# Retention, output projection and experts of a hybrid layer as one program block, with the output projection's first products inside the last retention tile

### What does this kernel compute?

```python
D_MODEL, SEQ, CHUNK, N_MEM = 1024, 1024, 64, 256

def reference(x, mem, positions, ...):
    mem_n = rms_norm(mem, mem_norm_g)
    xn = rms_norm(h, mix_norm_g)                       # h = x
    proj = xn @ w_in
    qa, ka, va, qb, kb, vb, gb, qc = jnp.split(proj, splits, axis=-1)
    out_a = merge_heads(chunked_relpos_attention(qah, kah, split_heads(va, A_HEADS), rel_bias))
    ret = head_group_norm(chunkwise_retention(qbh, kbh, vbh), ret_gn_g)
    out_b = (jax.nn.silu(gb.astype(jnp.float32)) * ret).astype(h.dtype)
    out_c = memory_cross_attention(qc, mem_n, w_mem_kv, qn_c, kn_c)
    h = h + jnp.concatenate([out_a, out_b, out_c], axis=-1) @ w_out
    hn = rms_norm(h, ffn_norm_g).reshape(b * s, d)
    h = h + hierarchical_moe(hn, ...)                  # top-1 of 4 groups, top-2 of its 8 experts
    return h
```

### Which lines change?

The block of B/C now also holds O and E, and the clearing of semaphores with its barrier stands between A and B/C instead (the semaphores shared by A and B/C are kept). The output weights get a place of their own, are loaded in pairs in the first four retention tiles, and are split by ScalarE and VectorE during retention tiles 2 to 7. Mixed tiles 0 and 1 are turned on TensorE in the last two retention tiles. In the last retention tile TensorE does 11 of the 16 product steps (three matmuls each) of the first output tile between the steps of the retention, into the two banks that the projections and the transposes used, and the other 5 behind it; the state update of the last tile, which nothing reads, is left out. The loads of the routing constants stand behind the store of the last mixed tile. Expert buffers have other addresses.

```diff
-    def reuse_sems(self):
...
+    def reuse_sems(self, kept):
...
+        self.nc.clear_and_free_semaphores(self.sems[kept:])
         self.nc.all_engine_barrier()
...
+        self.sems = self.sems[:kept]
     def psum(self, name, banks=1):
         return self.ctx.enter_context(self.nc.psum_tensor(name, [P, 512 * banks], F32))
...
+class Mixer:
...
+    B = 2
+    def __init__(self, c, d, base, high, low_x, ident, xTh, xTl, x_place):
+        nc, KB = c.nc, 1024
+        at = lambda name, shape, offset, dt=F32: nc.alloc_sbuf_tensor_at("o_" + name, shape, dt, offset=offset)
+        self.d, self.ident, self.mTh, self.mTl = d, ident, xTh, xTl
+        self.raw, self.wl = at("w_raw", [P, KD, D], base), at("wl", [P, KD, D], base, F32R)
+        places = [base + 32 * KB + 4 * KB * k for k in range(4)] + [low_x, low_x + 4 * KB] + [high, high + 4 * KB]
+        self.wh = [at(f"wh{k}", [P, D], places[k], F32R) for k in range(KD)]
+        self.m = [at("m0", [P, D], x_place), at("m1", [P, D], high + 8 * KB)]
...
+        s_ = lambda name: c.sem("o_" + name)
+        self.m_in, self.x_in, self.h_out, self.hn_out = ([s_(f"{n}{b}") for b in range(self.B)] for n in ("m_in", "x_in", "h_out", "hn_out"))
+        self.xt_done, self.xt_hi, self.xt_lo, self.ht_done = map(s_, ("xt_done", "xt_hi", "xt_lo", "ht_done"))
+        self.y_done, self.h_done, self.hn_done = map(s_, ("y_done", "h_done", "hn_done"))
...
+        self.XT, self.Y = c.bank2[0], c.bank2[1]
+        self.FIRST = (c.bank[1], c.bank[0])
...
+    def load_w(self, sp, k):
+        sp.dma_start(self.raw[:, k, :], rows(self.d["w_out"], KD)[:, k, :]).then_inc(self.w_in[k // 2], 16)
+    def load_m(self, sp, t, stored):
+        sp.wait_ge(stored, 16 * (t + 1))
+        if t >= self.B:
+            sp.wait_ge(self.xt_done, t - self.B + 1)
+        sp.dma_start(self.m[t % self.B][:], self.d["mix"][t * P:(t + 1) * P, :]).then_inc(self.m_in[t % self.B], 16)
...
+    def split_hi(self, act, k):
+        act.wait_ge(self.w_in[k // 2], 32)
+        act.activation(self.wh[k][:], self.raw[:, k, :], ACT.Copy).then_inc(self.w_hi, 1)
+    def split_lo(self, dve, k):
+        dve.wait_ge(self.w_hi, k + 1)
+        dve.tensor_tensor(self.wl[:, k, :], self.raw[:, k, :], self.wh[k][:].bitcast(F32), ALU.subtract).then_inc(self.w_lo, 1)
+    def turn(self, pe, t):
+        pe.wait_ge(self.m_in[t % self.B], self.loads(t))
+        if t:
+            pe.wait_ge(self.xt_lo, t)
+        xs = self.m[t % self.B][:].rearrange("p (m k) -> p k m", k=KD)
+        for k in range(KD):
+            mm = pe.transpose(self.XT[:, k * P:(k + 1) * P], xs[:, k, :], self.ident[:])
+        mm.then_inc(self.xt_done, 1)
+    def turned_hi(self, act, t):
+        act.wait_ge(self.xt_done, t + 1)
+        if t >= self.B:
+            act.wait_ge(self.y_done, 2 * (t - self.B + 1))
+        act.activation(self.mTh[:, t % self.B, :], self.XT[:], ACT.Copy).then_inc(self.xt_hi, 1)
+    def turned_lo(self, dve, t):
+        dve.wait_ge(self.xt_hi, t + 1)
+        dve.tensor_tensor(self.mTl[:, t % self.B, :], self.XT[:], self.mTh[:, t % self.B, :].bitcast(F32), ALU.subtract).then_inc(self.xt_lo, 1)
+    def sums(self, t, half):
+        return self.Y[:, 512 * half:512 * half + 512] if t else self.FIRST[half][:]
+    def products(self, pe, t, half, ks=range(KD)):
+        cols = slice(512 * half, 512 * half + 512)
+        for k in ks:
+            if t == 0 and half == 0:
+                pe.wait_ge(self.w_lo, k + 1)
+            m = slice(k * P, (k + 1) * P)
+            mm = product(pe, self.sums(t, half), (self.mTh[:, t % self.B, m], self.mTl[:, t % self.B, m]),
+                         (self.wh[k][:, cols], self.wl[:, k, cols]), k == 0, k == KD - 1)
+        if ks[-1] == KD - 1:
+            mm.then_inc(self.y_done, 1)
+    def residual(self, dve, t, half):
+        b = t % self.B
+        dve.wait_ge(self.y_done, 2 * t + half + 1)
+        if half == 0:
+            dve.wait_ge(self.x_in[b], self.loads(t))
+            if t >= self.B:
+                dve.wait_ge(self.h_out[b], self.loads(t - self.B))
+                dve.wait_ge(self.hn_done, t - self.B + 1)
+                dve.wait_ge(self.ht_done, t - self.B + 1)
+        cols = slice(512 * half, 512 * half + 512)
+        dve.tensor_tensor(self.h[:, b, cols], self.sums(t, half), self.x[:, b, cols], ALU.add).then_inc(self.h_done, 1)
...
-                sp.dma_start(w_out_row(raw, t), rows(d["w_out"], KD)[:, t, :]).then_inc(w_out_in, 16)
+                for k in range(2 * t, min(2 * t + 2, KD)):
+                    M.load_w(sp, k)
...
+                if t == LAST - 1:
+                    sp.wait_ge(ssx_done, NT)
+                    M.load_m(sp, 0, mix_out)
+                    pj.wait_full(sp, LAST, QC)
+                    M.load_m(sp, 1, mix_out)
+                    M.load_x(sp, 0)
+                    M.load_x(sp, 1)
+                    M.load_m(sp, 2, mix_out)
                 sp.wait_ge(mix_done, 2 * t + 2)
                 sp.dma_start(d["mix"][t * P:(t + 1) * P, AW:D], mixt[:]).then_inc(mix_out, 16)
-            sp.wait_ge(w_out_in, 16 * KD)
...
+                if t == LAST - 1:
+                    act.wait_ge(xt_lo, NT)
+                    M.split_hi(act, 4)
+                    M.split_hi(act, 5)
...
+                if 4 <= t + 2 < 8:
+                    M.split_hi(act, t - 2)
+                if t >= LAST - 1:
+                    M.turned_hi(act, t - (LAST - 1))
...
                     sum_squares(t + 2)
+                if t == LAST - 1:
+                    M.split_hi(act, 6)
+                    M.split_hi(act, 7)
         @block.tensor
...
                     project(t + 1, QK)
+                else:
+                    pj.wait_hi(pe, LAST, QC)
+                    pe.wait_ge(M.xt_lo, 1)
+                    M.products(pe, 0, 0, range(5))
...
                 mm.then_inc(sb_done, 1)
+                if t == LAST:
+                    M.products(pe, 0, 0, range(5, 6))
                 tr.wait_free(pe, t, QCT)
...
                 if t + 1 < NT:
                     project(t + 1, VG)
+                else:
+                    M.products(pe, 0, 0, range(6, KD))
+                    M.products(pe, 0, 1, range(3))
                 pe.wait_ge(exp_done, CH * (t + 1))
                 pe.wait_ge(sm_done, t + 1)
...
                 mm.then_inc(pt_done, 1)
+                if t >= LAST - 1:
+                    M.turn(pe, t - (LAST - 1))
...
-                tr.wait_before(pe, t, U, False)
-                for p in range(BH // 2):
-                    cols = slice(p * P, (p + 1) * P)
-                    mm = pe.matmul(TR[:, cols], qkr[:, BW + p * P:BW + (p + 1) * P], v[:, t % 2, cols], start=True, stop=True)
-                mm.then_inc(tr.full, 1)
                 if t + 1 < NT:
+                    tr.wait_before(pe, t, U, False)
+                    for p in range(BH // 2):
+                        cols = slice(p * P, (p + 1) * P)
+                        mm = pe.matmul(TR[:, cols], qkr[:, BW + p * P:BW + (p + 1) * P], v[:, t % 2, cols], start=True, stop=True)
+                    mm.then_inc(tr.full, 1)
...
                                        stop=b == MT - 1, skip_group_check=True)
                 mm.then_inc(o_done, 1)
+            M.products(pe, 0, 1, range(3, KD))
...
+                if t == LAST:
+                    M.split_lo(dve, 6)
                 dve.wait_ge(rc_done, t + 1)
                 dve.tensor_tensor(heads(qcn[:]), heads(qc[:]), wide(rc[:], HD), ALU.mult).then_inc(qcn_done, 1)
-                if t:
+                if t == LAST:
+                    norm(t - 1)
+                    M.split_lo(dve, 7)
+                elif t:
                     norm(t - 1)
                     finish(t - 1)
                 tr.wait_full(dve, t, QCT)
                 dve.tensor_scalar(qTC[:], tiles(TR[:, 0:CW]), gqc8[:], None, ALU.mult).then_inc(tr.lo, 1)
+                if t == LAST:
+                    finish(t - 1)
...
+                if t == LAST:
+                    break
+                if 3 <= t < 6:
+                    M.split_lo(dve, t - 3)
+                if t == LAST - 1:
+                    for k in (3, 4, 5):
+                        M.split_lo(dve, k)
+                    M.turned_lo(dve, 0)
...
-                if t + 1 < NT:
...
-            finish(NT - 1)
-def phase_o(c, d, block, o_, st, ids, btab, ptab, routed, ids_in, planned, X, E):
+                rotate(t + 1)
+            M.residual(dve, 0, 0)
+            M.turned_lo(dve, 1)
+            center(LAST)
+            M.residual(dve, 0, 1)
+            cent_sums(LAST)
+            norm(LAST)
+            finish(LAST)
...
-            load_m(0)
-            sp.dma_start(ident[:], d["ident"]).then_inc(ident_in, 16)
             sp.dma_start(wr[:, :, 0:NG], rows(d["w_router_group"], KD)).then_inc(wr_in, 16)
             sp.dma_start(wr[:, :, NG:NLG], rows(d["w_router_expert"], KD)).then_inc(wr_in, 16)
```

(170 more changed lines are left out.)

32 lines of the change are left out of this document (10 added, 22 removed).

### What did one profiled run look like?

The page is one execution under the profiler, slowest core; times in us unless marked ns, Lnnn a source line. Parts: engine busy times, 40 slices in busy tenths (PEclk is TensorE's granted clock), DMA queues, the critical chain, the costliest instruction groups (busy, mean ns, idle before and its releaser), DMA issues.

```text
span 1322.2 us, 18074 instructions
## 1 busy us (share of the span) xinstructions
PE 1183.9 (90%) x6152; PEld 996.6 (75%) x6152; DVE 873.5 (66%) x1088; ACT 720.4 (54%) x840; POOL 355.7 (27%) x373
## 2 busy tenths in 40 slices
PE   5799999987899997599937999999999999999994
PEld 4688888876788876488836888877787778777873
DVE  5456555665344553446576988888888888888881
ACT  5355554556333331222235777777777777777772
POOL 0422211201242341111121432333233323333331
PEclk9999999998899996699968999999999999999997
DMA  7211110352122210365416999999999999999972
GB/s 272 80 41 41 40 41 25 92 227 65 64 82 70 72 49 24 122 217 197 175 60 255 384 370 371 363 358 366 361 356 352 360 365 355 360 361 366 354 257 76
DMA packets 60945, 279.32 MB, mean 211 GB/s; under 512 B 15184, under 2 KB 16992, under 8 KB 36320
## 3 DMA queue, kind: packets, MB, share of 16 engines
q1 hardware_dynamic: 51168, 261.85, 52.4%
q0 software_dynamic: 9728, 16.82, 5.1%
HBM read 265.75 MB, written 29.65 MB: 223 GB/s over the span
## 4 chain that ended last, share of the span: by engine, by line
DMA 27%; PE 16%; DVE 8%; issue 4%; ACT 3%; POOL 0%; SPq 0%; POOLq 0%; DVEq 0%; ACTq 0%
DMA weights_raw<-w_gate_dram 25%; DVE expert_l L1827 5%; PE pair L98 4%; PE pair L99 4%; PE pair L100 4%; DVE e_xtl L2047 3%; ACT e_xth L1945 2%; PE pair L1560 1%; PE bank L1595 1%; DMA e_xg<-hn_dram,row_ids 1%; PE pair L1992 0%; POOL row_dram L1493 0%; DMA row_dram<-o_pair,o_dest 0%; DMA e_ident<-ident_dram 0%; DMA row_ids<-row_dram 0%
## 5 line engine op out<-in xcount | busy, mean ns | idle before, releaser
L1827 DVE TENSOR_TENSOR expert_l<-weights_raw,expert_h 128x2048 fp32r<-128x2048 f32 x192 | 428.9, 2284 | 19.4 <-ACT expert_h L1823 19.3
L1823 ACT ACTIVATE expert_h<-weights_raw 128x2048 fp32r<-128x2048 f32 x192 | 366.2, 1914 | 137.3 <-DMA weights_raw<-w_gate_dram 81.3
L98 PE MATMUL pair<-expert_h,e_xth 128*128 128x512 f32 x512 | 206.9, 404 | 25.0 <-DVE e_xtl L2047 25.0
L99 PE MATMUL pair<-expert_l,e_xth 128*128 128x512 f32 x512 | 201.6, 394 | 0.0
L100 PE MATMUL pair<-expert_h,e_xtl 128*128 128x512 f32 x512 | 201.5, 394 | 0.0
L98 PEld LDWEIGHTS pair<-expert_h,e_xth 128*128 128x128 f32 x512 | 97.3, 190 | 53.9 <-issue 29.6
L1921 POOL DMA_INDIRECT out_dram<-e_y,e_ix_y x32 | 98.5, 3078 | 137.0 <-ACT e_y L1955 135.9
L100 PEld LDWEIGHTS pair<-expert_h,e_xtl 128*128 128x128 f32 x512 | 96.8, 189 | 22.0
L99 PEld LDWEIGHTS pair<-expert_l,e_xth 128*128 128x128 f32 x512 | 97.0, 189 | 18.6
L98 PE MATMUL pair<-expert_h,e_hth 128*128 128x512 f32 x256 | 103.0, 402 | 1.9 <-DVE e_htl L2051 1.9
L100 PE MATMUL pair<-expert_h,e_htl 128*128 128x512 f32 x256 | 101.0, 394 | 0.0
(11 more groups left out here) (294 smaller groups left out, 2397.0 us busy)
## 6 DMA issues: line engine op xcount, KB each, us to landing
weights_raw<-w_gate_dram SPq DMA_DIRECT2D x64, 1024.0 KB, 12.6
weights_raw<-w_up_dram SPq DMA_DIRECT2D x64, 1024.0 KB, 12.9
weights_raw<-w_down_dram SPq DMA_DIRECT2D x64, 1024.0 KB, 12.9
a_raw<-w_in_dram SPq DMA_DIRECT2D x8, 768.0 KB, 11.3
b_raw<-w_in_dram SPq DMA_DIRECT2D x8, 640.0 KB, 11.9
a_xt<-x_turned_dram SPq DMA_DIRECT2D x8, 512.0 KB, 3.3
a_x<-x_dram SPq DMA_DIRECT2D x8, 512.0 KB, 4.2
b_xt<-x_turned_dram SPq DMA_DIRECT2D x8, 512.0 KB, 3.4
```

The costliest lines, as they stand in the source:

```text
L98: pe.matmul(out, ah, bh, start=first, stop=False, skip_group_check=True)
L99: pe.matmul(out, ah, bl, start=False, stop=False, skip_group_check=True)
L1823: act.activation(self.part(self.h, j), self.part(self.raw, j), ACT.Copy).then_inc(self.hi[j], 1)
L1827: eng.tensor_tensor(self.part(self.l, j), self.part(self.raw, j), self.part(self.h, j).bitcast(F32), ALU.subtract).then_inc(self.lo[j], 1)
```

### How fast was the old version?

| | |
|---|---|
| time, median of 3 runs | 1324.27 us (1319.71 to 1324.79) |
| time of the profiled execution | 1323.94 us |
| its span | 1322.2 us |
| TensorE busy | 1183.9 us, 90% |
| VectorE busy | 873.5 us, 66% |
| ScalarE busy | 720.4 us, 54% |
| GpSimd busy | 355.7 us, 27% |
| mean granted TensorE clock | 0.953 |

### Did it help?

The kernel now needs 1.2% less time.

The changed kernel takes 1308.12 us at the median (1304.06 to 1308.87, 4 runs) against 1324.53 us (1319.71 to 1325.26, 4 runs, one more than in the table above): a ratio of 0.9877, 95% interval 0.9846 to 0.9909. That is 16.4 us less, by medians; 1299 was forecast, and 1308 lies just above the range. Run again later it took 1307.9 us (1307.25 to 1308.94). The profiled execution shown here is the fastest of the four, 1304.06 us with a span of 1302.2, so the two traces differ by 20.0 us; 1.8 of these were there before the change acts, at the end of the attention stage, whose last store is issued at 310.76 instead of 312.55 us.

What follows compares the result with a forecast made beforehand. The prediction took a serial passage between blocks, not any engine's work, as the bound. Its terms, 27 + 2 - 2 - 1 - 1 = 25 us less, gave 1299 us, range 1293 to 1307.

Steps and rivals of the forecast that it cites:

- the serial passage: From last retention products (531.7 us) to output loop (563.0): no engine's work bounds it; loop begins at 536, 27 us less.
- a faster retention: Last retention tile: filled with 33 output matmuls, it may keep the clock at 0.94 instead of 0.58, 2 us more gain.
- the clearing: Semaphore clearing with its barrier, moved to the start of the retention: costs about 2 us.
- the splits: Output weight splits in the retention: they delay the dense tile before the last, costing about 1 us.
- the constants: Routing constants, issued only after the last store: VectorE waits for them ahead of its next tile, costing up to 1 us.
- the products left over: Directly behind the last retention tile: the other 15 of the first output tile's 48 matmuls take about 4 us.
- the loop behind is TensorE's own chain and shifts as a whole: Output loop behind the first output tile: should move earlier as a whole, and the experts with it; no separate size.
- The way to a slower kernel: Half-clock products stretch the last tile, splits six before, clearing costs a late split: 35 us delays, 1334 us; slower 0.02.

### Why was the prediction wrong?

**The main cause of the outcome: about 29 us were gained up to the output loop, and 11 of them were lost again in it, most of these in a wait of 7.2 us at its start.** The change takes away the block boundary between the retention and the output stage, and puts 33 of the 48 matmuls of the first output tile inside the last retention tile. In the two traces the turn of mixed tile 2, with which the loop begins, came at 532.4 us instead of 562.9; 1.8 us of that arose in the attention stage, which the change does not touch (its last store is issued at 310.8 us in this trace and between 312.55 and 312.94 in the other six). From this turn to the next, TensorE needed 14.4 us before and 22.1 us after, because it waited 7.2 us for the load of mixed tile 3. From there to the last tile's logits it needed 91.1 us before and 94.6 us after. The rest of the kernel, to the end, took the same time within a microsecond. Loading tile 3 ahead and finishing the retention's last columns before the residual, with nothing else changed, brought the kernel from 1308.1 to 1297.8 us, near the forecast of 1299. That it comes so near is in part luck, as the terms missed both ways: 25.6 us for the serial passage where 27 were put, 4 for a faster retention where 2 were, 0.9 for the clearing where 2 were, nothing left of the splits and the constants where 1 each was put, and 1.6 us lost in the loop where nothing was put. That is 27.1 us, against 25.

**Right: the serial passage was the bound, and its removal the gain.** Before, 31.2 us lay between the last retention product (531.7) and the turn of tile 2 (562.9); after, 5.6 us (526.8 to 532.4). That is 25.6 us less, where the forecast had 27. With its terms for the clock, the clearing and the splits the forecast put the start of the loop 26 us earlier; it was 28.7 once the attention stage's 1.8 are taken off.

**Right, but too small: the clock in the last retention tile.** The forecast took 2 us for a denser tile. From the first split of the retention stage to its last product it was 216.6 us before and 212.6 after, 4 us less. Nearly all of it is the last tile: 20.4 us instead of 23.8, with the granted clock at 0.94 of 2.4 GHz instead of 0.58. A part may be the state update that this tile now leaves out. But with the products taken out again, and the state update still out, the tile took 25.5 us at a clock of 0.60, and the kernel was 8.5 us slower than the one that has the products and, like it, no wait in its loop.

**Too small: the products left over.** The last 15 of the 48 matmuls were put at 4 us; they took 5.6, as the clock had fallen to 1.2 GHz during the small matmuls of the retention just before (64 columns each): the granted clock from 526.8 to 532.4 us was 0.57, and ten of the 14 steps from one to the next are 0.43 us, against 0.23 at the full clock. In the kernel with only the residual moved, whose trace has the full clock there, the same 15 took 3.4 us. The forecast's price of 0.27 us each came from 14.1 us for the 48 in the kernel before, where both spacings occur; with the turn of a tile that lies among them it would be 0.29. By the Trainium skill, "TensorE: Matmul & The Clock Gate", section "Wait — 56ns, not 53.3ns?", matmuls of 512 columns start 426.7 ns apart at 1.2 GHz, and the trace agrees with its 0.43 us.

**Too large: the moved clearing of semaphores.** It was put at 2 us. From the last work of the attention stage to the first of the retention it was 1.75 us before and 2.7 after: 0.9 us. The splits of the output weights, put at 1 us, cost nothing that shows: the seven retention tiles ahead of the last took 192.8 us before and 192.2 after.

**The step that failed: the cost of the late routing constants.** The forecast said that issuing the constants behind the last store costs up to 1 us, since VectorE would wait for them ahead of its next tile. It priced VectorE's own wait and nothing behind it. With the load of tile 3 out of the way, that wait does cost TensorE 1.0 us, and the turn behind it ran at half clock. But behind it stood, in order, the low part of tile 2, the first normalized tile, its store on SyncE, and only then in SyncE's queue the load of tile 3, which took 4.7 us more to land, in a stretch (547 to 554.4 us) where the DMA engines were 84% busy. In the kernel before the load had the same place in the queue, but was issued 8.5 us ahead of its turn; now TensorE's work came 30 us earlier and the load only 19. The constants' last transfer landed at 546.6, and TensorE got its tile at 554.5. The load needed none of this: its buffer had been free since 521. Issued at 522, with the rest of the kernel as it was, it took away 6.2 us of the 7.2 us wait and 7.2 us of the time. By the Trainium skill, "DMA: Bandwidth & Descriptors", section "Anatomy of one DMA — SWDGE (gpsimd) path", the engines that move the data do not wait on semaphores; the wait is on the issuing sequencer before it dispatches. The trace agrees: SyncE's queue issued nothing from 543.5 us until 549.32, when the normalized tile was done and its store went out, and the load followed at 549.73.

**The second half of that step: VectorE's order behind the retention.** The forecast put nothing for the time at which the last mixed store, and with it the constants, could be issued. In the kernel before it came 5.4 us behind the last retention product (531.7 to 537.1); now it came 10.0 us behind it (526.8 to 536.7), since the residual of the first output tile was put ahead of the last norm, and waited 4.1 us for products that now stood behind the retention. So the store, and with it every constant, was issued hardly earlier than before (536.7 against 537.1 on the two traces), although TensorE began its loop 30 us earlier. With the residual moved behind, the store was again 5.4 us behind the last retention product, and the time 1301.2 us.

**Wrong as well: that the loop behind is TensorE's own chain and shifts as a whole.** It hung on the load of tile 3, and from that turn on it lost 3.6 us more. With no wait for tile 3 the same stretch took 92.7 us, so 2.0 of the 3.6 belong to the restart at half clock after the pause, where the turn took 1.97 us and not 1.12, and the products behind it 0.43 us each at first. The remaining 1.6 us come from a slower pace that every trace of the changed kernel and its edits shows, which needs 15.22 us for a tile of the loop where 14.95 were needed.

**The way to a slower kernel** that the forecast named, up to 35 us of delays from a stretched last tile, stretched tiles before it and a late split, did not come about: the products did not stretch the last tile, and the splits were hidden in the earlier ones; in the last but one, which has most of them, TensorE stayed busy 26.5 of 27 us.

**Open.** The cause of the 1.6 us was not tried. The constants were never issued earlier by themselves; that they hold the load back is read from the chain of waits and from the two moves around them. The profiled runs differ by 20.0 us and the medians by 16.4, and 1.8 of that gap are seen in the attention stage; counted behind that stage, the traces of two executions of the changed kernel are 18.2 and 16.7 us below the one before.

### What carries over to other kernels?

When a block boundary is taken away, list what the old prologue did for free, here loads of constants and of the next tiles, and follow each one through every queue that it now stands in, down to the load at the end, not only to its own landing. A load whose buffer is free should not stand behind a store that depends on other work. Filling a sparse tile with later products pays twice, by the work moved and by the clock kept, but only as far as nothing else holds the start of the stage behind it: here 8.5 us with the way free, and 5.1 us (by medians) where the kernel with the products still had a 5 us wait behind them.

### What did the runs show of the hardware that was not expected?

Matmuls of the same shape ran at different spacing in the same stage: at full granted clock the output products start about 0.228 us apart before the change and 0.234 after, which over the 48 of a loop tile makes the 15.22 us instead of 14.95 that all five kernels with the change show. Among what the change altered are the buffer addresses; which part of it sets the pace was not tried. In the retention's projections, from 483.8 to 486.1 us, both kernels show 0.233 us. The Trainium skill, "TensorE: Matmul & The Clock Gate", section "Wait — 56ns, not 53.3ns?", has 215.7 ns for 512 columns at 2.4 GHz; both measured spacings of these float32r products are above that. A pause of 1.0 us between the small matmuls of the logits and a turn was followed by a turn of 1.94 us at a granted clock of 0.52, about as slow as after a pause of 7.2 us (1.97 us at 0.50); without a pause the same turn took 1.12 us at 1.00.
